# Reordering the attention units of two fused transformer blocks: when y is normalised, when the exponentials run, and where one square root stands

## The diff under test

In the second mixer, the factors that normalise y are spread into banks 4 and 5 instead of 6 and 7, and VectorE normalises y before it reads the first scores; TensorE makes the first scores only after that, and no longer waits for it before the first transposes. In each unit ScalarE runs the exponentials of unit it+2 before the output copy and the split of a chunk, where they came after these, and VectorE reads the scores of unit it+2 before it normalises the probabilities of unit it+1. The remaining arithmetic on y moves into unit 0, its high half to unit 1 and its low half to unit 2. The two splits of the FoX projection move to units 4 and 6 on both engines, the second one on ScalarE ahead of the output copy. In the first block the square root of the layer norm moves from unit 3, ahead of the exponentials, to the end of unit 2.

```diff
--- before.py
+++ after.py
@@ -692,15 +692,16 @@
                 pe.wait_ge(S["factors"], k + 2)
                 if 2 * k > 0:
                     pe.wait_ge(S["normed_by_head"], 2 * k)
-                spread_factors(6)
+                if k == 2:
+                    pe.wait_ge(S["y_centred"], 2)
+                spread_factors(4 if k == 2 else 6)
 
             def f_scores(it):
 
                 t, i = divmod(it, TT)
                 w = P * (i + 1)
                 if it == 0:
-                    pe.wait_ge(S["normed_by_head"], 4)
-                    pe.wait_ge(S["y_centred"], 2)
+                    pe.wait_ge(S["normed_by_head"], 6)
                 else:
                     pe.wait_ge(S["f_scores_read"], 2 * it)
                 for h in range(2):
@@ -737,8 +738,6 @@
                 if it == 7:
                     rwkv_rows(1, 0, 3, NT)
                 pe.wait_ge(S["f_probs"], it + 1)
-                if it == 0:
-                    pe.wait_ge(S["normed_by_head"], 6)
                 for b in range(2 * (i + 1)):
                     mm = pe.transpose(bank[6][:, b * P:(b + 1) * P], fs_t[:, it % 2, b * P:(b + 1) * P], ident[:])
                 mm.then_inc(S["f_probs_turned"], told.one("f_probs_turned"))
@@ -888,16 +887,16 @@
                 w = 2 * P * (i + 1)
                 act.wait_ge(S["f_probs_turned"], it + 1)
                 a.activation(fpT[:, 0:w], bank[6][:, 0:w], ACT.Copy).then_inc(S["fpT_ready"], told.one("fpT_ready"))
+                if it + 2 < FUNITS:
+                    f_exps(it + 2)
+                if it == 6:
+                    split(B_FP + 1)
                 act.wait_ge(S["f_pv_done"], it + 1)
                 a.activation(Y_hi[:, HT + t, i * P:(i + 1) * P], bank[7][:, 0:P], ACT.Copy).then_inc(
                     S["f_out_hi"], told.one("f_out_hi"))
-                if it < 4:
+                if it < 5:
                     split(B_GA + 3 + it + 3)
-                if it in (5, 6):
-                    split(B_FP + it - 5)
-                if it + 2 < FUNITS:
-                    f_exps(it + 2)
-                if it == 3:
+                if it == 1:
                     act.wait_ge(S["y_ready"], 1)
                     a.activation(Y_hi[:, 0:HT, :], y_t, ACT.Copy).then_inc(S["y_hi"], told.one("y_hi"))
             for n in range(B_FP, ffn_at[2]):
@@ -1111,27 +1110,20 @@
             for k in range(3):
                 factors(None, k + 2)
                 gates(k)
-                if k == 2:
-                    break
                 dve.wait_ge(S["factors_spread"], k + 2)
                 for t in range(HT):
-                    o = bank[6 + t // 2][:, t % 2 * T:t % 2 * T + T]
+                    o = bank[(4 if k == 2 else 6) + t // 2][:, t % 2 * T:t % 2 * T + T]
                     name = "normed_by_head" if t % 2 else None
-                    q = (fq, fk)[k][:, t, :]
-                    done = name or "dve_step"
-                    v.scalar_tensor_tensor(out=q, in0=o, scalar=q_gain if k == 0 else col("fox_k_norm_2"),
-                                           in1=q, op0=ALU.mult, op1=ALU.mult).then_inc(S[done], told.one(done))
-                    dve.wait_ge(S[done], told.value(done))
-
-            def y_normed():
-
-                dve.wait_ge(S["factors_spread"], 4)
-                for t in range(HT):
-                    o = bank[6 + t // 2][:, t % 2 * T:t % 2 * T + T]
-                    done = "normed_by_head" if t % 2 else "dve_step"
-                    v.tensor_tensor(y_t[:, t, :], y_t[:, t, :], o, ALU.mult).then_inc(S[done], told.one(done))
-                    dve.wait_ge(S[done], told.value(done))
-
+                    if k == 2:
+                        done = name or "dve_step"
+                        v.tensor_tensor(y_t[:, t, :], y_t[:, t, :], o, ALU.mult).then_inc(S[done], told.one(done))
+                        dve.wait_ge(S[done], told.value(done))
+                    else:
+                        q = (fq, fk)[k][:, t, :]
+                        done = name or "dve_step"
+                        v.scalar_tensor_tensor(out=q, in0=o, scalar=q_gain if k == 0 else col("fox_k_norm_2"),
+                                               in1=q, op0=ALU.mult, op1=ALU.mult).then_inc(S[done], told.one(done))
+                        dve.wait_ge(S[done], told.value(done))
             def f_scores_in(it):
 
                 t, i = divmod(it, TT)
@@ -1164,7 +1156,6 @@
                     S["f_probs"], told.one("f_probs"))
 
             f_scores_in(0)
-            y_normed()
             f_scores_in(1)
             f_probs_out(0)
             split(B_GA + 5)
@@ -1174,32 +1165,30 @@
                 if it < 5:
                     j = 3 + it
                     out_bank(n, (gate_2a if j < 4 else gate_2b)[:, 2 * (j % 4):2 * (j % 4) + 2, :])
+                if it + 2 < FUNITS:
+                    f_scores_in(it + 2)
                 if it + 1 < FUNITS:
                     f_probs_out(it + 1)
-                if it + 2 < FUNITS:
-                    f_scores_in(it + 2)
                 dve.wait_ge(S["f_out_hi"], it + 1)
                 v.tensor_tensor(Y_lo[:, HT + t, i * P:(i + 1) * P], bank[7][:, 0:P],
                                 Y_hi[:, HT + t, i * P:(i + 1) * P].bitcast(F32), ALU.subtract).then_inc(
                     S["f_out_lo"], told.one("f_out_lo"))
-                if it < 4:
+                if it < 5:
                     split(n + 3)
-                if it in (5, 6):
-                    split(B_FP + it - 5)
+                if it == 6:
+                    split(B_FP + 1)
                 if it == 0:
                     for t in range(HT):
                         v.tensor_scalar(y_t[:, t, :], y_t[:, t, :], col("rwkv_lnx_g_2", t),
                                         col("rwkv_lnx_b_2", t), ALU.mult, ALU.add).then_inc(
                             S["dve_step"], told.one("dve_step"))
                     dve.wait_ge(S["dve_step"], told.value("dve_step"))
-                if it == 1:
                     v.tensor_tensor(flat(y_t), flat(y_t), flat(bonus), ALU.add).then_inc(
                         S["dve_step"], told.one("dve_step"))
                     dve.wait_ge(S["dve_step"], told.value("dve_step"))
-                if it == 2:
                     v.tensor_tensor(flat(y_t), flat(y_t), flat(g_out), ALU.mult).then_inc(
                         S["y_ready"], told.one("y_ready"))
-                if it == 3:
+                if it == 2:
                     dve.wait_ge(S["y_hi"], 1)
                     v.tensor_tensor(Y_lo[:, 0:HT, :], y_t, Y_hi[:, 0:HT, :].bitcast(F32), ALU.subtract).then_inc(
                         S["y_lo"], told.one("y_lo"))
@@ -1648,11 +1637,6 @@
                         S["act_step"], told.one("act_step"))
                 k = min(nb, 4) * P
                 a.activation(pT[:, 0:k], bank[6][:, 0:k], ACT.Copy).then_inc(S["pT_ready"], told.one("pT_ready"))
-                if it == 3:
-                    act.wait_ge(S["sq_used"], 4 * state["norm"] + 4)
-                    a.activation(ln_std, bank[3][:, 0:T], ACT.Sqrt, bias=eps[:, 1:2], scale=1.0 / D).then_inc(
-                        S["ln_std"], told.one("ln_std"))
-                    state["norm"] += 1
                 if it == 1:
                     act.wait_ge(S["centred"], 1)
                     for p in range(4):
@@ -1668,6 +1652,11 @@
                     S["attn_hi"], told.one("attn_hi"))
                 if it < UNITS - 2:
                     split(A_GA + it + 3)
+                if it == 2:
+                    act.wait_ge(S["sq_used"], 4 * state["norm"] + 4)
+                    a.activation(ln_std, bank[3][:, 0:T], ACT.Sqrt, bias=eps[:, 1:2], scale=1.0 / D).then_inc(
+                        S["ln_std"], told.one("ln_std"))
+                    state["norm"] += 1
                 if it == UNITS - 2:
                     silu_rows(PW_ROWS[0])
             split(A_GA + UNITS + 2)
```

## The program it belongs to

```python
def first_block(x, ...):           # the parts that the change touches
    a = dilated_attention(q, k, v, rel_bias)           # 4 heads x 3 groups, softmax
    c = silu(layer_norm(causal_depthwise_conv(c)))     # sqrt of the variance
    ...

def rwkv7_mixer(p, ...):
    y = rwkv7_recurrence(r, decay, k, v, -kk, kk * a)
    mu = mean(y, axis=-1); var = mean(square(y - mu), axis=-1)     # by head
    y = ((y - mu) * rsqrt(var + LNX_EPS)) * lnx_g + lnx_b
    y = (y + bonus) * g
    return y

def fox_mixer(p, f_bias, q_norm, k_norm):
    q = rms_norm_2(heads(q), q_norm); k = rms_norm_2(heads(k), k_norm)
    log_f = log_sigmoid(f_lo + f_bias)
    return forgetting_attention(q, k, v, log_f)        # 8 heads of 64, causal softmax

def second_block(x, ...):
    x = x + 0.5 * swiglu(rms_norm_2(x, ffn1_norm), ...)
    p = rms_norm_2(x, mix_norm) @ w_in
    y_a = rwkv7_mixer(...) @ rwkv_proj
    y_b = fox_mixer(...) @ fox_proj
    x = x + (gate_a * y_a + gate_b * y_b) @ w_out
    x = x + 0.5 * swiglu(rms_norm_2(x, ffn2_norm), ...)
    return rms_norm_2(x, final_norm)
```

## Baseline

| | |
|---|---|
| median of 3 runs | 1147.66 us (1146.01 to 1148.23) |
| profiled execution | 1147.66 us, span 1145.8 us |
| granted TensorE clock, mean | 0.992 of full speed |
| PE busy | 1115.2 us, 97% of the span |
| PEld (weight loads) | 1056.3 us, 92% |
| DVE (VectorE) | 771.7 us, 67% |
| ACT (ScalarE) | 559.3 us, 49% |
| chain that ended last | PE 90%, DVE 5%, ACT 3%, issue 1% |

### Profiler output for the unedited kernel

The page is one execution under the profiler, slowest core; times in us unless marked ns, Lnnn a source line. Parts: engine busy times, 40 slices in busy tenths (PEclk is TensorE's granted clock), DMA queues, the critical chain, the costliest instruction groups (busy, mean ns, idle before and its releaser), DMA issues.

```text
span 1145.8 us, 22050 instructions
## 1 busy us (share of the span) xinstructions
PE 1115.2 (97%) x9558; PEld 1056.3 (92%) x9558; DVE 771.7 (67%) x1030; ACT 559.3 (49%) x668; POOL 178.4 (16%) x127
## 2 busy tenths in 40 slices
PE   7999999999999999999999999999999999999997
PEld 6999999999899999889999989999989989999996
DVE  3988978757687777766455567984368675564564
ACT  6433344494665555564334348623244656343343
POOL 4998783000000000000000000113030000000000
PEclk9999999999999999989999999999999999999999
DMA  8676553355366555536555573423134454655651
GB/s 255 197 262 217 184 184 111 113 183 176 127 205 203 185 181 184 183 127 196 192 183 187 180 219 112 148 76 112 40 116 143 148 164 138 220 172 192 198 176 44
DMA packets 146557, 190.00 MB, mean 166 GB/s; under 512 B 7579, under 2 KB 131035, under 8 KB 146351
## 3 DMA queue, kind: packets, MB, share of 16 engines
q1 hardware_dynamic: 145023, 184.28, 49.8%
q0 software_dynamic: 1264, 4.55, 1.1%
q10 hardware_dynamic: 192, 0.05, 0.0%
HBM read 187.79 MB, written 2.65 MB: 166 GB/s over the span
## 4 chain that ended last, share of the span: by engine, by line
PE 90%; DVE 5%; ACT 3%; issue 1%; DMA 0%; ACTq 0%; DVEq 0%
PE bank L2132 22%; PE bank L2133 21%; PE bank L2134 21%; PE bank L2248 6%; PE bank L2249 6%; PE bank L2250 6%; PE bank L579 2%; DVE w_lo L1727 1%; PE bank L647 1%; PE bank L2193 1%; ACT w_hi L1436 1%; DVE x L1801 1%; PE bank L554 1%; PE bank L2386 1%; ACT sq L1450 0%
## 5 line engine op out<-in xcount | busy, mean ns | idle before, releaser
L2132 PE MATMUL bank<-X_hi,w_hi 128*128 128x256 f32 x1840 | 526.5, 286 | 3.0 <-issue 2.9
L2133 PE MATMUL bank<-X_lo,w_hi 128*128 128x256 f32 x1840 | 522.4, 284 | 0.0
L2134 PE MATMUL bank<-X_hi,w_lo 128*128 128x256 f32 x1840 | 522.3, 284 | 0.0
L1436 ACT ACTIVATE w_hi<-w_raw 128x2048 fp32r<-128x2048 f32 x171 | 325.9, 1909 | 157.2 <-PE bank L2134 119.9
L1727 DVE TENSOR_TENSOR w_lo<-w_raw,w_hi 128x2048 fp32r<-128x2048 f32 x146 | 337.2, 2312 | 50.1 <-ACT w_hi L1436 49.8
L2132 PEld LDWEIGHTS bank<-X_hi,w_hi 128*128 128x128 f32 x1840 | 354.8, 193 | 8.4 <-issue 6.2
L2133 PEld LDWEIGHTS bank<-X_lo,w_hi 128*128 128x128 f32 x1840 | 354.8, 193 | 1.2
L2134 PEld LDWEIGHTS bank<-X_hi,w_lo 128*128 128x128 f32 x1840 | 354.6, 193 | 0.0
L1839 DVE TENSOR_TENSOR arena<-bank,rstd 128x512 f32<-128x512 f32 x66 | 45.6, 691 | 187.3 <-PE bank L2134 179.6
L1355 POOL TENSOR_TENSOR w_lo<-w_raw,w_hi 128x2048 fp32r<-128x2048 f32 x24 | 111.3, 4646 | 32.2 <-ACT w_hi L1436 32.1
L2248 PE MATMUL bank<-w_hi,Y_hi 128*128 128x512 f32 x264 | 103.3, 391 | 1.2 <-DVE Y_lo L1867 1.2
(11 more groups left out here) (293 smaller groups left out, 1279.7 us busy)
## 6 DMA issues: line engine op xcount, KB each, us to landing
w_raw<-in_ffn_w_dram SPq DMA_DIRECT2D x66, 1024.0 KB, 5.4
w_raw<-in_w_in_dram SPq DMA_DIRECT2D x53, 1024.0 KB, 5.2
w_raw<-in_w_up_dram SPq DMA_DIRECT2D x22, 1024.0 KB, 5.1
w_raw<-in_w_down_dram SPq DMA_DIRECT2D x11, 1024.0 KB, 5.0
w_raw<-in_w_out_dram SPq DMA_DIRECT2D x8, 1024.0 KB, 5.1
w_raw<-in_conv_pw_w_dram SPq DMA_DIRECT2D x4, 1024.0 KB, 5.0
w_raw<-in_w_attn_out_dram SPq DMA_DIRECT2D x2, 1024.0 KB, 4.9
w_raw<-in_rwkv_proj_dram SPq DMA_DIRECT2D x2, 1024.0 KB, 5.1
```

The costliest lines, as they stand in the source:

```text
L1436: a.activation(w_hi[slot][:, :], raw[slot][:, :], ACT.Copy).then_inc(S["w_hi"], told.one("w_hi"))
L2132: pe.matmul(o, wh, xh, start=start, stop=False, skip_group_check=True)
L2133: pe.matmul(o, wh, xl, start=False, stop=False, skip_group_check=True)
L2134: return pe.matmul(o, wl, xh, start=False, stop=stop, skip_group_check=True)
```

## On the chip

Run time went up by 0.69%.

| | before | after |
|---|---|---|
| median | 1147.66 us (1144.59 to 1148.27, 5 runs) | 1155.91 us (1152.56 to 1157.04, 5 runs) |
| span of the profiled execution | 1145.8 us | 1154.9 us |
| PE busy | 1115.2 us | 1118.4 us |
| chain that ended last | PE 90%, DVE 5%, ACT 3%, issue 1% | PE 88%, DVE 6%, ACT 4%, issue 2% |

The ratio after to before is 1.0069, 95% interval 1.0053 to 1.0085: slower. The work is the same (9558 matmuls in both), so the question is where TensorE waits or runs slower.

What follows compares the result with a forecast made beforehand. TensorE, streaming weight chunks back to back, was taken to set the end in both stretches; -0.7 + 2.0 + about 7.5 = +8.8 us, taken as +8.4, gave 1156.0 us, 8 times in 10 between 1149.8 and 1160.5.

Steps and rivals of the forecast that it cites:

- main cause: Second mixer's attention: ScalarE and VectorE steps become serial in each unit, about 7.5 us of the forecast loss.
- The first scores' wait: Second mixer: first scores share banks 4 and 5, so wait for four normalising products; 2.0 us of new TensorE idle.
- The serial ring of ScalarE and VectorE: Second mixer's attention units: turn about 7.8 us against 7.7 us on TensorE; idle 4 us, then 3 to 4 us.
- The mis-sized term: Second mixer, unit 2: copy of the probabilities sits behind ScalarE's whole late unit; 4 us of TensorE idle.
- The two products moved into unit 0: Second mixer, unit 0: two further products of 1.22 us with their waits add some 3 us.
- The square root moved in the first block: First block: ScalarE reaches unit 4's exponentials about 0.7 us sooner, taken off unit 5's 1.52 us wait.

## Review

### Why the prediction was right, and which of its steps were not

The time was forecast at 1156.0 us and came at 1155.91 us, with the right sign and the right main cause. That it came so close is in part luck: one loss was left out (2.64 us) and another was taken too large (7.5 us for 5.15), and the two about cancel.

**The main cause.** The second mixer's attention takes 9.81 us longer. The larger part, 5.15 us, comes from the place of the exponentials: ScalarE runs the exponentials of unit it+2 ahead of the output copy and of the high half of the next weight chunk. These exponentials wait for VectorE's row maximum, VectorE's low half waits for that high half, and the next row maximum comes behind the low half: two engines that had overlapped now take turns, in a ring. In the changed kernel one turn of a unit with two blocks of keys takes 7.65 us, while TensorE needs 7.74 us for such a unit before the change (873.87 to 881.61), so a lag is hardly made up; in the last units TensorE's own work is 3.6 to 4.9 us, and it waits. VectorE's four turns from unit 2's scores to unit 6's take 34.04 us, and took 29.12 before. With only the exponentials put back, TensorE's time from unit 0's transposes to the last product with the values fell from 49.07 to 43.91 us (43.92 before the change), and the four turns to 29.15 us. With that order alone put into the kernel before, the time was 1.0077 of before. The other 4.66 us are a new wait of TensorE in front of the first scores and the slow clock behind it.

**The first scores' wait: right.** The last factor spread was moved into the two banks that the first scores write, so the scores wait for four products of 1.78 us together. Forecast 2.0 us; measured 1.96 us of idle, 2.02 us of delay.

**What that wait does to the clock: left out.** Behind it TensorE ran at a granted clock of 0.50 for 5 us and at 0.89 on average for the next 5, where it had 1.00 before; in the profiled execution that cost 2.64 us, more than the wait. With 16 extra matmuls filling the wait the clock stayed at 1.00 and these 2.64 us were gone (7.09 us from the first scores to unit 0's transposes, 7.10 before the change). The page "TensorE: Matmul & The Clock Gate" of the Trainium skill, section "HAM oscillation — how this bites in real kernels", describes this for a kernel whose TensorE waits on DMA transfers between bursts: the clock gate falls to half, and the next burst starts slow. This case agrees in kind, with 0.50 behind a wait of 1.96 us on VectorE, shorter than the waits there; behind 2.43 us of idle at unit 2 the clock stayed at 1.00.

**The serial ring of ScalarE and VectorE: right in kind, too large.** Forecast were a turn of 7.8 us and a loss of 7.5 us: 4 at unit 2 and 3 to 4 in the last units. Measured were 7.65 us, and 2.43 us of idle at unit 2 and 2.3 us in the last units (5.15 us with small delays around them). The mis-sized term is mostly unit 2's, 4 us forecast against 2.43 us; the low clock did not hide it, since without any low clock ahead of it (y normalised late again) that wait was 2.50 us.

**The two products moved into unit 0: the lag came, the cost is not theirs.** They were to add some 3 us of lag, and the turn of unit 0 did take 10.71 us where a later one takes 7.65. But with the exponentials put back and the products left crowded, no wait was left behind them. With the products spread again, y's halves made later and the exponentials early, the wait at unit 2 went, one of 2.02 us came at unit 4, and TensorE waited 1.81 us more for the low half of y; the four turns took 34.05 us, as in the changed kernel, and the time was 1.0102 of before, no better than the change itself (1.0069). The crowding decides where the lag of the ring is felt, not how large it is.

**The square root moved in the first block: right, with a wait that was not foreseen.** It was to let ScalarE reach unit 4's exponentials 0.7 us sooner, which would come off a wait of 1.52 us. They start 4.09 us after unit 3's transposes, 4.82 before the change, and 0.73 us was gained (18.69 to 17.96 us between the transposes of units 3 and 5). All of the 1.52 us at unit 5 went, but not all of it is gain: the probabilities' copy of unit 3, now behind the square root, is waited for 0.94 us instead of 0.29.

The sum as forecast: -0.7 + 2.0 + 7.5 = 8.8 us. As measured in one profiled execution of each kernel: -0.73 + 2.02 + 2.64 + 5.15 = 9.1 us; the medians differ by 8.25 us. With the late normalisation and the late exponentials both put back, and the rest of the change kept, the ratio was 0.9992 (0.9983 to 1.0002): these two parts hold the whole loss, within that interval. Not separated is how much VectorE's new order and the earlier finish of y each spare when the exponentials are early.

### What to carry to other kernels

Before moving an instruction up on an in-order engine, follow what it waits for and what stands behind it on that engine: if something behind it feeds the engine that it waits for, the two engines take turns, and a stretch that had slack on both can become their sum. Price a new wait of TensorE as the idle time and the slower matmuls behind it, and read the granted clock, because a busy share of 100% does not show the second. Where several waits appear after a change, put back one part at a time: here the part that looked heaviest on VectorE cost nothing by itself.

### What was not expected of the hardware

How much clock a wait costs does not go by its length, nor by the work ahead of it. Three kernels run the same program up to unit 0's transposes, and in each TensorE waits 1.96 us at the first scores. Behind it 2.64 us were lost in the changed kernel, 2.79 us with the products spread again and 1.47 us with the exponentials put back, in one profiled execution of each. Behind the wait of unit 2 no clock was lost in the changed kernel (2.43 us of idle, granted clock 1.00 from 880 to 900 us); with the late normalisation 1.5 us were (2.50 us of idle), and shorter waits behind it gave them back, since there the two other engines set the pace. The Trainium skill says in the same page, "TensorE: Matmul & The Clock Gate", in "Part 1: The HAM clock gate", that the number of slow matmuls at the start of a kernel differs from run to run of one kernel. The three kernels that are equal up to the wait show such a spread in the middle of one.
